# Four more early weight slots, with H of the keys made in place, in a transformer block on eight cores

**Profile.** The page is one execution under the profiler, slowest core; times in us unless marked ns, Lnnn a source line. Parts: engine busy times, 40 slices in busy tenths (PEclk is TensorE's granted clock), DMA queues, the critical chain, the costliest instruction groups (busy, mean ns, idle before and its releaser), DMA issues.

```text
span 603.7 us, 7876 instructions; the slowest of 8 cores (597.1 to 603.7 us)
## 1 busy us (share of the span) xinstructions
PE 579.7 (96%) x3150; PEld 433.0 (72%) x3150; DVE 285.6 (47%) x487; ACT 178.7 (30%) x266; POOL 203.5 (34%) x101
## 2 busy tenths in 40 slices
PE   7999999999999999999999999999999999999863
PEld 4677887888888888888888888899797554533310
DVE  3643798665565565566355452049531622410002
ACT  3444743323323323324222123126322432200010
POOL 0333455444354354353445454436334000000000
PEclk8999998999999999999999999999999999999997
DMA  8992758566465456466566778228999999999991
GB/s 218 351 339 86 240 187 249 180 202 206 154 201 203 149 208 201 148 200 199 195 203 189 218 232 268 67 71 249 321 330 328 334 341 325 334 337 321 336 333 38
DMA packets 49908, 140.21 MB, mean 232 GB/s; under 512 B 5328, under 2 KB 10320, under 8 KB 48464
## 3 DMA queue, kind: packets, MB, share of 16 engines
q1 hardware_dynamic: 49728, 139.63, 71.2%
q10 hardware_dynamic: 144, 0.08, 0.1%
HBM read 139.42 MB, written 0.26 MB: 231 GB/s over the span
## 4 chain that ended last, share of the span: by engine, by line
PE 82%; DMA 9%; DVE 4%; issue 1%; SPq 1%; POOL 1%; ACT 1%; DVEq 0%; ACTq 0%
PE psum L629 19%; PE psum L631 19%; PE psum L630 19%; PE psum L728 13%; DMA ring<-in_ffn_out 3%; DMA ada_raw<-in_ada_w 3%; DMA ada_first<-in_ada 3%; PE psum L644 2%; DVE acc L1524 1%; PE psum L938 1%; PE psum L756 1%; PE psum L889 1%; PE psum L870 1%; PE psum L657 1%; POOL w_lo L595 1%
## 5 line engine op out<-in xcount | busy, mean ns | idle before, releaser
L595 POOL TENSOR_TENSOR w_lo<-raw,w_hi 128x1024 fp32r<-128x1024 f32 x74 | 185.4, 2507 | 240.7 <-ACT w_hi L1088 240.6
L629 PE MATMUL psum<-h_hi,w_hi 128*128 128x512 f32 x352 | 139.0, 395 | 0.0
L630 PE MATMUL psum<-h_lo,w_hi 128*128 128x512 f32 x352 | 137.9, 392 | 0.0
L631 PE MATMUL psum<-h_hi,w_lo 128*128 128x512 f32 x352 | 137.7, 391 | 0.0
L1524 DVE SCALAR_TENSOR_TENSOR acc<-ada_raw,cact,acc 128x512 f32<-128x512 f32 x98 | 115.5, 1215 | 40.4 <-DMA ada_raw<-in_ada_w 40.2
L1088 ACT ACTIVATE w_hi<-raw 128x1024 fp32r<-128x1024 f32 x74 | 78.0, 1054 | 63.4 <-PE psum L631 49.4
L629 PEld LDWEIGHTS psum<-h_hi,w_hi 128*128 128x128 f32 x352 | 66.5, 189 | 16.0 <-issue 2.5
L631 PEld LDWEIGHTS psum<-h_hi,w_lo 128*128 128x128 f32 x352 | 66.5, 189 | 14.2
L630 PEld LDWEIGHTS psum<-h_lo,w_hi 128*128 128x128 f32 x352 | 66.4, 189 | 13.5
L629 PE MATMUL psum<-act_hi,w_hi 128*128 128x512 f32 (+1 forms) x198 | 72.9, 368 | 0.0
L631 PE MATMUL psum<-act_hi,w_lo 128*128 128x512 f32 (+1 forms) x198 | 72.4, 366 | 0.0
(11 more groups left out here) (289 smaller groups left out, 710.0 us busy)
## 6 DMA issues: line engine op xcount, KB each, us to landing
ada_raw<-in_ada_w SPq DMA_DIRECT2D x112, 256.0 KB, 4.3
raw<-in_ffn_in SPq DMA_DIRECT2D x44, 512.0 KB, 3.9
ring<-in_ffn_in SPq DMA_DIRECT2D x32, 512.0 KB, 10.0
ring<-in_mix_w SPq DMA_DIRECT2D x24, 512.0 KB, 10.8
ring<-in_ffn_out SPq DMA_DIRECT2D x22, 512.0 KB, 16.9
ada_first<-in_ada SPq DMA_DIRECT2D x8, 1024.0 KB, 15.1
raw<-in_ffn_out SPq DMA_DIRECT2D x16, 448.0 KB, 3.6
ring<-in_ffn_in SPq DMA_DIRECT2D x16, 384.0 KB, 16.5
```

What stands on the lines that cost most here:

```text
L595: gp.tensor_tensor(w_lo[:, p % 4, :], raw[:, p % 2, :], w_hi[:, p % 4, :].bitcast(F32), ALU.subtract).then_inc(split_done, 1)
L629: pe.matmul(o_, w_hi[:, wslot, ws], xh, start=first, stop=False)
L630: pe.matmul(o_, w_hi[:, wslot, ws], xl, start=False, stop=False)
L631: return pe.matmul(o_, w_lo[:, wslot, ws], xh, start=False, stop=last)
```

**Old kernel.**

- time, median of 3 runs: 606.65 us (604.27 to 608.13)
- the profiled execution's own time: 605.54 us
- its span, slowest core: 603.7 us
- PE / PEld busy: 579.7 us (96%) / 433.0 us (72%)
- DVE / POOL / ACT busy: 285.6 / 203.5 / 178.7 us
- DMA: 140.21 MB, mean 232 GB/s

**Computes.**

```python
x = layer_norm(x, ln_in_g, ln_in_b)
c_act = jax.nn.silu(c)
ada = (c_act @ w_ada[l] + b_ada[l]).reshape(c.shape[0], 3, 3, D_MODEL)
mod = lambda i, j: ada[:, i, j][:, None, :]
h = x * (1.0 + mod(0, 1)) + mod(0, 0)
x = layer_norm(ALPHA * x + 0.5 * mod(0, 2) * swiglu(h, ffn1_w_in[l], ffn1_w_out[l]), ln1_g[l], ln1_b[l])
h = x * (1.0 + mod(1, 1)) + mod(1, 0)
y = token_mixer(h, w_mix_in[l], ...)
x = layer_norm(ALPHA * x + mod(1, 2) * y, ln2_g[l], ln2_b[l])
h = x * (1.0 + mod(2, 1)) + mod(2, 0)
x = layer_norm(ALPHA * x + 0.5 * mod(2, 2) * swiglu(h, ffn2_w_in[l], ffn2_w_out[l]), ln3_g[l], ln3_b[l])
```

**Change tried.** H of the keys is written over the normalized rows in X, tile by tile, so `hh` is gone. Before it overwrites a tile of half 0, ScalarE makes that tile's part of `x_own` (`keep_own`); VectorE no longer computes `x_own`, and copies `h_own` out of H instead of computing it. The region of `hh` becomes four one-time ring slots, filled at the end of the second product with panels 0 to 3; panels 4 to 11 go to the eight slots over `h_hi`, six output panels sooner in the queue than panels 0 to 7 did. Of those eight slots four are used again before X, and four only at the end of the lap. X's slots now also wait for the low parts on GpSimd. The last modulation chunk is turned one output tile sooner.

```diff
-TURN_OUT = {0: 4, 3: 5, 6: 6}
+TURN_OUT = {0: 4, 3: 5, 5: 6}
...
-           + [O_H2 + 4096 * i for i in range(SLOTS_H2)] + [o + 4096 * i for o in (O_WHI, O_WLO) for i in range(2)])
-
-RING_EARLY = {14 + i: i for i in range(SLOTS_H1)}
-
-
-RING_LAP = ([SLOTS_H1 + i for i in range(SLOTS_ACT)] + list(range(SLOTS_H1))
-            + list(range(SLOTS_H1 + SLOTS_ACT, RING)))
+           + [O_H2 + 4096 * i for i in range(SLOTS_H2)] + [o + 4096 * i for o in (O_WHI, O_WLO) for i in range(2)]
+           + [O_ADARAW + 4096 * i for i in range(4)])
+
+SLOTS_ADA = 4
+EARLY = SLOTS_ADA + SLOTS_H1
+RING_EARLY = {8 + i: SLOTS_ADA + i for i in range(SLOTS_H1)} | {OUT_PANELS - SLOTS_ADA + i: i for i in range(SLOTS_ADA)}
+RING_LAP = ([SLOTS_H1 + i for i in range(SLOTS_ACT)] + list(range(KT - SLOTS_ADA))
+            + list(range(SLOTS_H1 + SLOTS_ACT, RING)) + list(range(KT - SLOTS_ADA, SLOTS_H1)))
 
 
 def ring_slot(i):
 
-    return i if i < SLOTS_H1 else RING_LAP[(i - SLOTS_H1) % RING]
+    if i < SLOTS_ADA:
+        return RING + i
+    return i - SLOTS_ADA if i < EARLY else RING_LAP[(i - EARLY) % RING]
...
                 if i in RING_EARLY:
 
                     sp.wait_ge(panels_used, IN_PANELS)
+                    if RING_EARLY[i] < SLOTS_ADA:
+
+                        sp.wait_ge(ada_used, len(ADA_UNITS))
+                        sp.wait_ge(ada_cols, N_ADA)
                     ring_panel(RING_EARLY[i])
...
-            for i in range(SLOTS_H1, N_RING):
-                if i == 2 * SLOTS_H1 + SLOTS_ACT:
-
-                    sp.wait_ge(own_made, 2)
+            at_x = EARLY + SLOTS_ACT + KT - SLOTS_ADA
+            for i in range(EARLY, N_RING):
+                if i == at_x:
+
+                    sp.wait_ge(own_made, 1)
                     sp.wait_ge(h_hi_done, 3 * KT)
-                if i == 2 * SLOTS_H1 + SLOTS_ACT + SLOTS_X:
-
                     sp.wait_ge(h_low_pool, N_LOW_POOL)
+                if i == at_x + SLOTS_X:
+
+                    sp.wait_ge(ring_used, SLOTS_ADA)
                     sp.dma_start(dist[:, :], dist_in[:, :]).then_inc(dist_landed, 16)
 
                     sp.wait_ge(panels_used, B_KV + GROUP)
                     sp.wait_ge(split_done, N_PANELS)
-                if i == 2 * SLOTS_H1 + SLOTS_ACT + SLOTS_X + SLOTS_W:
+                if i == at_x + SLOTS_X + SLOTS_W:
 
                     sp.wait_ge(panels_used, N_PANELS)
                 ring_panel(i)
...
-                gp.tensor_tensor(k_lo[:, m, tokens_of(h)], hh[:, m, tokens_of(h)], k_hi[:, m, tokens_of(h)].bitcast(F32),
+                gp.tensor_tensor(k_lo[:, m, tokens_of(h)], X[:, m, tokens_of(h)], k_hi[:, m, tokens_of(h)].bitcast(F32),
                                  ALU.subtract).then_inc(h_low_pool, 1)
...
+                def keep_own(m):
+
+                    act.activation(x_own[:, m % 4, m // 4, :], X[:, m, OWN0:T], ACT.Identity,
+                                   bias=mod[:, 3, m:m + 1], scale=mod[:, 2, m:m + 1]).then_inc(x_scaled, 1)
+
...
                 def make(h, m):
                     act.wait_ge(xhat_done, KT * (h + 1) + m + 1)
-                    to = psum[:, LOW_BANK, 0:HALF] if m in LOW_DVE[h] else hh[:, m, tokens_of(h)]
+                    if h == 0:
+                        keep_own(m)
+                        act.wait_ge(x_scaled, KT + m + 1)
+                    to = psum[:, LOW_BANK, 0:HALF] if m in LOW_DVE[h] else X[:, m, tokens_of(h)]
                     act.activation(to, X[:, m, tokens_of(h)], ACT.Identity,
                                    bias=mod[:, 1, m:m + 1], scale=mod[:, 0, m:m + 1]).then_inc(h_made, 1)
...
                 make_first(0)
+                keep_own(0)
                 make(0, 1)
...
                 src = psum[:, SUM_BANK if k == 0 and h == 0 else LOW_BANK, 0:HALF]
+                if h == 0 and k > 0:
+                    dve.tensor_copy(h_own[:, k, :], src[:, HALF - OWN - HALO:])
...
                 late_tile(1)
+                dve.tensor_copy(h_own[:, 0, :], psum[:, SUM_BANK, HALF - OWN - HALO:HALF])
                 late_sum(1)
...
-                dve.wait_ge(xhat_done, 2 * KT)
-                link(dve.tensor_tensor(h_own[:, :, :], X[:, :, OWN0 - HALO:T], over_tokens(mod[:, 0, :], HALO + OWN),
-                                       ALU.mult))
-                dve.tensor_tensor(h_own[:, :, :], h_own[:, :, :], over_tokens(mod[:, 1, :], HALO + OWN),
-                                  ALU.add).then_inc(own_made, 1)
+                dve.tensor_copy(h_own[:, 1:5, :], X[:, 1:5, OWN0 - HALO:T])
+                dve.wait_ge(h_made, 2 * (KT - 1))
+                dve.tensor_copy(h_own[:, 6:8, :], X[:, 6:8, OWN0 - HALO:T]).then_inc(own_made, 1)
...
-            link(dve.tensor_tensor(own, X[:, :, OWN0:T].rearrange("p (h c) t -> p h c t", h=2), by_tile(mod[:, 2, :]),
-                                   ALU.mult))
-            dve.tensor_tensor(own, own, by_tile(mod[:, 3, :]), ALU.add).then_inc(own_made, 1)
```

More of the change, by code:

```diff
@@ L169, with landed_sem @@
            + [o + 4096 * i for o in (O_RAW, O_WHI + 2 * 4096, O_WLO + 2 * 4096) for i in range(2)]
-           + [O_H2 + 4096 * i for i in range(SLOTS_H2)] + [o + 4096 * i for o in (O_WHI, O_WLO) for i in range(2)])
-RING_EARLY = {14 + i: i for i in range(SLOTS_H1)}
-RING_LAP = ([SLOTS_H1 + i for i in range(SLOTS_ACT)] + list(range(SLOTS_H1))
-            + list(range(SLOTS_H1 + SLOTS_ACT, RING)))
-def ring_slot(i):
-    return i if i < SLOTS_H1 else RING_LAP[(i - SLOTS_H1) % RING]
+           + [O_H2 + 4096 * i for i in range(SLOTS_H2)] + [o + 4096 * i for o in (O_WHI, O_WLO) for i in range(2)]
[5 more added lines that the diff above has]
+            + list(range(SLOTS_H1 + SLOTS_ACT, RING)) + list(range(KT - SLOTS_ADA, SLOTS_H1)))
+def ring_slot(i):
+    if i < SLOTS_ADA:
+        return RING + i
+    return i - SLOTS_ADA if i < EARLY else RING_LAP[(i - EARLY) % RING]
+def landed_sem(i):
+    slot = ring_slot(i)
+    return (slot - SLOTS_ADA if slot >= RING else slot) // 2
 def freed_by(i):
-    return max((j for j in range(max(i - RING, 0), i) if ring_slot(j) == ring_slot(i)), default=-1)
+    return max((j for j in range(i) if ring_slot(j) == ring_slot(i)), default=-1)
 def landed_count(i):
     last = min(i - i % 2 + 1, N_RING - 1)
-    return 16 * sum(ring_slot(j) // 2 == ring_slot(i) // 2 for j in range(last + 1))
+    return 16 * sum(landed_sem(j) == landed_sem(i) for j in range(last + 1))
 MORE_LOADS = {B_KV + i: 1 for i in range(GROUP)}
@@ L226, in need @@
         eng.wait_ge(sem, value)
-def over_tokens(cols, n):
-    return cols.rearrange("p (m o) -> p m o", o=1).broadcast_to([P, KT, n])
 def build(nc, xT, cols, ada_w, ada1, ffn1_in, ffn1_out, kv_w, w1, w2, pos, ident_in,
@@ L253, in build @@
         scr = at("scr", [P, 4, T], O_SCR)
-        hh = at("hh", [P, KT, T], O_ADARAW)
         hbuf = at("hbuf", [P, KT, T], O_REGION + 20480)
@@ L265, in build @@
         first_b = at("first_b", [P, 8], R + 89600)
-        ring = [at(f"ring{i}", [P, 1024], RING_AT[i]) for i in range(RING)]
+        ring = [at(f"ring{i}", [P, 1024], RING_AT[i]) for i in range(len(RING_AT))]
         B = O_RING + 4096 * SLOTS_ACT
@@ L495, in ring_panel @@
                 need(sp, ring_used, freed_by(i) + 1)
-                sp.dma_start(ring[ring_slot(i)][:, 0:width], src).then_inc(ring_landed[ring_slot(i) // 2], 16)
+                sp.dma_start(ring[ring_slot(i)][:, 0:width], src).then_inc(ring_landed[landed_sem(i)], 16)
             def rows(w, k, col=0, width=1024):
@@ L720, in landed @@
             def landed(i):
-                pe.wait_ge(ring_landed[ring_slot(i) // 2], landed_count(i))
+                pe.wait_ge(ring_landed[landed_sem(i)], landed_count(i))
                 return ring[ring_slot(i)]
@@ L1463, in normalize @@
                 dve.wait_ge(scaled, n)
-                dve.tensor_tensor(X[:, m, tokens_of(h)], X[:, m, tokens_of(h)], psum[:, b, HALF:], ALU.mult).then_inc(xhat_done, 1)
+                dve.tensor_tensor(X[:, m, tokens_of(h)], X[:, m, tokens_of(h)], psum[:, b, HALF:],
+                                  ALU.mult).then_inc(xhat_done, 1)
             def first_h(h):
@@ L1676, in _ @@
             ins.then_inc(q_twice_made, 1)
-            dve.wait_ge(own_made, 2)
             dve.wait_ge(h_hi_done, 3 * KT)
```

**Outcome.** Run time went up by 1.4%.

| | before | after |
|---|---|---|
| median of the timed runs | 605.62 us | 614.42 us |
| profiled execution's own time | 605.54 us | 615.12 us |
| its span, slowest core | 603.7 us | 613.2 us |
| DMA share, MB | 71.2%, 139.63 | 69.8%, 139.63 (first queue) |

The ratio is 1.0144, 95% interval 1.0089 to 1.0199: the change makes the kernel slower by 1.4%. The forecast was 605.3 us. Some executions of every kernel here take some per cent longer, with a lower granted clock on the cores of one die or both; ratios and intervals leave these out (three of five with the earlier turn alone), medians do not.

The account below looks back on a forecast made before the run. The prediction took the DMA engines as the limit from about 410 us until the last panel of the second feed-forward. A 2 us gain less 0.7 us of TensorE delay gave about 1.3 us gained: 605.3 us, between 601.5 and 608.5.

Parts of the forecast that it names:

- the part up to 410 us as slack: Ahead of 410 us the DMA engines idle (13 GB/s from 400 to 410), room for earlier transfers.
- The earlier loads as free: Four more panels (2 MB, about 6.3 us) load in the slack ahead of 410 us, with no cost set there.
- The strongest way to a slower time: Queue stall near 430 us eats the gain at the gates, ScalarE delays TensorE by 2 us: 608.5 us.
- hole at 430 us: About 430 us, panels reusing slots of the keys' region wait for the fifth to eighth own product: some 2 us lost.
- The gates on the queue: Panels let through ahead of later gates stay 18 (X free), 22 (keys' end), 28 (values' end); only backlog there is gained.
- The gain of 2 us from the backlog: At the keys' and values' gates, at most about 4 us of the slowest engine's backlog can go; 2 us taken.
- The 2 us that the prediction took for an empty queue: At the values' gate, a panel would land some 2 us after issue with an empty queue, an estimate, against 5.8 us.
- ScalarE's extra work: Ahead of H of the first half, eight small activations, some 0.3 us each, 2.4 us in all; TensorE 0.7 us late.

**Why the prediction was wrong.**

The prediction was 605.3 us, 1.3 us faster, from a second half bound by the DMA engines; 614.42 us was measured, 1.4% slower than the kernel before.

The main cause is one line that looks like bookkeeping: the last modulation chunk is turned (the finished sums `acc` multiplied by ones on TensorE) ahead of output tile 5 of the first feed-forward instead of 6, so that its buffers are free for the new slots. TensorE reaches tile 5 before VectorE has added up that chunk, and waits 2.4 to 8.0 us on seven of eight cores; after the wait its clock is at 1.2 GHz for part of the next 20 us (0.62 and 0.70 granted on the slowest core, with 0.43 us between products at first in place of 0.23), which takes 3.3 to 5.0 us more. With that line alone undone, and all the rest of the change in place, the kernel took 605.59 us, a ratio of 1.0003 (0.9984 to 1.0023). So the whole loss goes through this line.

The size of the loss needs a second part. Loading the eight early ring panels (weights of the stages from the mixer on) six output panels sooner puts them into the same in-order queue as the modulation weights and the panels, and the sums end about 4 us later (36.4 us after the turn ahead of tile 3, mean of the three kernels that load them so, against 32.3 in the three that do not). They are not late on every core: with the panels sooner some cores stay at 32 to 34 us and others reach 36 to 41; with the panels late none goes beyond 34.7. With the earlier turn but the ring panels late, 609.66 us were measured (ratio 1.0074, 1.0051 to 1.0098); with the ring panels sooner but the turn as before, 605.71 us (1.0009). One part costs 0.7%, the other nothing, both together 1.4%.

Point by point:

- **The turn one tile sooner, put at nothing.** This is the step that failed. The prediction took the part up to 410 us as slack that the earlier transfers could fill, and its sum has no term for the earlier turn, though that is part of the change. TensorE is full there only while what it needs is ready. In the profile before, VectorE's last modulation sum ended at 362.6 us and the turn that needs it stood at 375.4 us (the lines below, VectorE and TensorE of the slowest core): 12.8 us of slack, of which the change takes a tile, 15.0 us. Both could be read before the change was made, and the difference, 2.1 us, was to be expected on that core even with nothing else late. With the earlier turn alone, waits of 0.9 to 2.1 us were measured on five cores; in the changed kernel, 0.6 to 8.0 us on all eight.

```profile
360.48 2.15 DVE L1524 SCALAR_TENSOR_TENSOR acc<-ada_raw,cact,acc 128x512 f32<-128x512 f32 x1 [0.66 <-DMA ada_raw<-in_ada_w]
...
375.44 1.84 PE L644 MATMUL psum<-ones,acc 128*128 128x2 f32 x16
```

- **The earlier loads as free.** The prediction moved 6.3 us of transfers ahead of 410 us and set nothing against them there. They are free of cost by themselves (the ring panels sooner, with the turn as before: 605.71 us, nothing waits), but they lengthen the loop of panel, split, residual step and modulation weights from 15.2 to as much as 19.5 us per output tile, and so make the wait at the earlier turn longer. The strongest way to a slower time that was named, a hole at 430 us and ScalarE 2 us late for 608.5 us, was another one.
- **The gates on the queue.** The claim that the number of panels ahead of each later gate is unchanged, so that most of the earlier loading is given back, holds, and all of it is given back. The changed kernel with only the turn put back shows it, in the windows below (PE, PEld, DVE, ACT, POOL, clock, DMA share, GB/s): from 410 to 450 us its slowest core moves 291, 329, 227 and 255 GB/s for ten microseconds each, 11.0 MB in all, where the kernel before moves 274, 339, 325 and 332, or 12.7 MB. It had loaded 2.1 MB more by 410 us; 1.7 MB of that are given back by 450 us, and from 450 to 475 us it moves another 1.1 MB less (285 GB/s against 327), so nothing of the 2.1 MB is left.

```profile
410.00:420.00 10.00, 9.53 (x80) 9.12 (x78) 7.38 (x25) 8.40 (x20) 6.08 (x6) 1.00 1.01 291
420.00:430.00 10.00, 10.00 (x76) 7.68 (x76) 6.23 (x17) 6.96 (x15) 5.12 (x7) 1.00 0.92 329
430.00:440.00 10.00, 10.00 (x81) 8.61 (x80) 1.68 (x12) 1.06 (x1) 0.88 (x1) 1.00 0.81 227
440.00:450.00 10.00, 10.00 (x86) 10.00 (x85) 3.46 (x9) 2.15 (x3) 5.36 (x3) 1.00 0.82 255
450.00:475.00 25.00, 24.82 (x222) 17.38 (x221) 8.84 (x31) 6.41 (x14) 4.80 (x5) 1.00 0.94 285
```

- **The hole at 430 us.** The prediction had the queue run nearly empty there, a hole of some 2 us. It is there: with the turn put back the queue has nothing it may issue from 419.2 to 429.69 us, the rate falls to 227 GB/s, and the DMA engines are busy for 0.81 and 0.82 of the two windows from 430 to 450 us, 3.7 us short in all, where the kernel before has them full. In the changed kernel the queue stands still from 431.1 to 441.98 us.

```profile
418.53 0.63 SPq L499 DMA_DIRECT2D ring<-in_pool_w  x1
429.69 7.54 SPq L499 DMA_DIRECT2D ring<-in_mix_w  x8
```

- **The gain of 2 us from the backlog.** Mis-sized: the changed kernel with the turn put back gains nothing (ratio 1.0003). The prediction took the backlog of the DMA engines at the gates as time that could be gained. The backlog is less at the keys' gate: `dist`, the last transfer ahead of it, lands 11.2 us after its issue instead of 17.1. At the next gate it is back: the first panel behind the gate at the end of the values lands 5.6 us after its issue, 5.8 before, and the time from the first 2 MB transfer behind the feed-forward to the end is no shorter (193.7 us, 192.8 before, mean of eight cores). The 2 us that the prediction took for an empty queue are shown by no run; the panel issued at 429.69 us, after the queue had stood still for 10.5 us, took 3.4 us to land.

```profile
dist<-in_dist SPq DMA_DIRECT2D x1, 256.0 KB, 11.2
...
ring<-in_branch_a SPq DMA_DIRECT2D x1, 512.0 KB, 5.6
```

- **ScalarE's extra work.** The eight small activations take 0.42 to 0.44 us each, not the 0.3 us of the estimate, and TensorE waits 0.8 us for low parts of the keys' input (0.2 us before), so 0.6 us more: the 0.7 us late that was forecast fits. The Trainium skill gives 186 ns for an activation with immediate scale and bias, 0.833 ns more per element and about 93 ns more for each of the two that is a pointer operand (ScalarE: Activation LUTs, "What ACT_TABLE_LOAD costs"). Both are pointer operands here, so by that page 64 elements would take 0.43 us, an estimate; this trace agrees.

What is not settled: why the waits differ so much from core to core (0.6 to 8.0 us in one execution of the same program), and so what the loss would be on another day. The sums end between 32.4 and 39.9 us after the turn ahead of tile 3 on the eight cores; that this is the cores' competition for memory was not tried. How the 1.4% divides between the wait and the clock is known from the trace of one execution only.

**What to carry to other kernels.**

When a buffer is freed sooner to be used again, look up who produces its last contents and when: the distance from that producer's end to the consumer's old place is the slack, and a move larger than it turns into a wait on the engine that bounds the kernel, however idle the transfers are. Treat a wait on TensorE as longer than it is: behind waits of 0.8 to 8.0 us the lower clock cost some 2 to 5 us more here. Loading more ahead of a stage gains only if a gate that comes later lets more through too; count the transfers admitted before each gate in both kernels.

**What was not expected of the hardware.**

Even short waits of TensorE bring its clock down: with the earlier turn alone, cores that waited 0.9 to 2.1 us had a granted clock of 0.66 or 0.83 in the ten microseconds around them and lost 1.8 to 4.1 us beyond the wait (measured from the turn ahead of tile 3 to the issue of the first 2 MB transfer behind the feed-forward), while the cores without a wait stayed at 1.00 and lost at most 0.2 us. Each of these waits stands right ahead of the turn's 16 small products (128x2, 1.84 us in all); the same products without a wait leave the clock at 1.00, in the kernel before on all eight cores. The loss behind a wait shows no clear growth with it: 3.5 us behind 0.9 us, 4.1 behind 1.1, 1.9 behind 1.3, 3.4 behind 2.4, 5.0 behind 6.8 and 4.6 behind 8.0. Two cores that waited 0.3 and 0.6 us kept the clock at 1.00.
